# Expert rows moved by indirect DMA through DRAM tables instead of one-hot matmuls

### What does this kernel compute?

```python
def moe_swiglu(h, w_router, b_router, w_gate, w_up, w_down):
    logits = jnp.einsum('bsd,de->bse', h, w_router) + b_router
    top_val, top_idx = lax.top_k(logits, TOP_K)                 # 2 of 8 experts
    top_w = jax.nn.softmax(top_val, axis=-1)
    gates = jnp.einsum('bsk,bske->bse', top_w, jax.nn.one_hot(top_idx, N_EXPERTS))
    y = jnp.zeros_like(h)
    for e in range(N_EXPERTS):
        y = y + gates[..., e:e + 1] * swiglu(h, w_gate[e], w_up[e], w_down[e])
    return y                                                    # D_FF = 2816
```

### What was edited?

Two tables in DRAM, of 8 experts by 256 rows of 1024 floats, are filled with zeros during the mixers of layers 0 and 1. After the routing VectorE computes for each token two row numbers (256 times the expert, plus the rank in it). GpSimd stores the normalised rows at these numbers with four indirect DMAs of 128 rows, waits for all four, and then, expert by expert, loads 128 contiguous rows into `S1`; TensorE transposes them (8 transposes of 128x128). The outputs are copied from PSUM to `y_next` by ScalarE and stored to the second table by GpSimd. After the last expert four indirect loads bring each token its two output rows, and VectorE forms the weighted sum. The one-hot matrices, their transposes, the gather and scatter matmuls, and VectorE's additions per expert go away. The store of an expert's outputs needs `y_next` free, which the wait on `s_moved` in `y_rows` keeps.

```diff
-        rows_hi = hT_hi[:, :, :].rearrange("p (t a) b -> p t (a b)", t=NT)
-        rows_lo = hT_lo[:, :, :].rearrange("p (t a) b -> p t (a b)", t=NT)
+        xg_dram = nc.dram_tensor("expert_rows", (NE * SEQ, D), f32, kind="Internal").ap()
+        yg_dram = nc.dram_tensor("expert_outputs", (NE * SEQ, D), f32, kind="Internal").ap()
...
+            def expert_rows():
+
+                pool.wait_ge(s_zero, 64)
+                pool.wait_ge(s_idx, 1)
+                pool.wait_ge(s_hrow, 1)
+                for c in range(2):
+                    for t in range(NT):
+                        nc.gpsimd.indirect_dma_start(
+                            out=xg_dram, out_offset=bass.IndirectOffsetOnAxis(ap=idx[:, 2 * c + t:2 * c + t + 1], axis=0),
+                            in_=ZU[:, t, D:2 * D], in_offset=None).then_inc(s_moved, 16)
+
+                pool.wait_ge(s_res, NT * (3 * DEPTH - 1))
+                pool.wait_ge(s_moved, 64)
+                pool.wait_ge(s_rounds, 1)
+                nr = pool.value_load(rounds[0:1, 0:1], min_val=1, max_val=2)
+
+                def held():
+
+                    nc.gpsimd.sem_inc(s_turn, 1)
+
+                def load(e, pr, r):
+                    nc.gpsimd.dma_start(S1[:, e, :], xg_dram[bass.ds(pr * (2 * SEQ) + r * P + SEQ * e, P), :]).then_inc(s_xe, 16)
+
+                def store(e, pr, r, q):
+                    pool.wait_ge(s_y, q * 2 + (e + 3))
+                    held()
+                    nc.gpsimd.dma_start(yg_dram[bass.ds(pr * (2 * SEQ) + r * P + SEQ * e, P), :],
+                                        y_next[:, e, :]).then_inc(s_moved, 16)
+
+                with pool.Fori(0, nr) as r:
+                    load(0, 0, r)
+                    with pool.Fori(0, NE // 2 - 1) as pr:
+                        q = pool.snap(r * (NE // 2) + pr)
+                        pool.wait_ge(s_gath, q * 2 + 1)
+                        held()
+                        load(1, pr, r)
+                        store(0, pr, r, q)
+                        pool.wait_ge(s_gath, q * 2 + 2)
+                        held()
+                        load(0, pool.snap(pr + 1), r)
+                        store(1, pr, r, q)
+                    pr = NE // 2 - 1
+                    q = pool.snap(r * (NE // 2) + pr)
+                    pool.wait_ge(s_gath, q * 2 + 1)
+                    held()
+                    load(1, pr, r)
+                    store(0, pr, r, q)
+                    store(1, pr, r, q)
+                pool.wait_ge(s_moved, nr * (16 * NE) + 64)
+                held()
+                for c in range(2):
+                    for t in range(NT):
+                        nc.gpsimd.indirect_dma_start(
+                            out=ZU[:, t, D * c:D * c + D], out_offset=None, in_=yg_dram,
+                            in_offset=bass.IndirectOffsetOnAxis(ap=idx[:, 2 * c + t:2 * c + t + 1], axis=0)).then_inc(s_back, 16)
...
                 gqa_rows(L)
+                for half in range(2):
+                    nc.gpsimd.dma_start((xg_dram, yg_dram)[L].rearrange("(n p) d -> p n d", p=P)[:, :, 512 * half:512 * half + 512],
+                                        zeros[:, :].unsqueeze(1).broadcast_to([P, NE * SEQ // P, 512])).then_inc(s_zero, 16)
...
-                    nc.gpsimd.memset(S1[:, :, :], 0.0).then_inc(s_added, 1)
+                    expert_rows()
...
-                ins = nc.scalar.activation(rows_hi[:, t, :], ZU[:, t, 0:D], ACT.Copy, scale=rstd[:, N_FFN + t:N_FFN + t + 1])
-            ins.then_inc(s_hrow_hi, 1)
+                ins = nc.scalar.activation(ZU[:, t, D:2 * D], ZU[:, t, 0:D], ACT.Copy, scale=rstd[:, N_FFN + t:N_FFN + t + 1])
+            ins.then_inc(s_hrow, 1)
...
-                nc.scalar.activation(ohT[:, e, :], ps[:, 7, 0:SEQ], ACT.Copy).then_inc(s_ohT, 1)
-                nc.scalar.activation(oT_hi[:, :, 0:P],
+                nc.scalar.activation(oT_hi[:, :, P * e:P * e + P],
                                      ps[:, 2 * e:2 * e + 2, :].rearrange("p b (k s) -> p (b k) s", k=4),
                                      ACT.Copy).then_inc(s_gath_hi, 1)
 
-            def y_hi(e, q):
+            def y_rows(e, q):
                 act.wait_ge(s_used, q * (11 * LOOP_UNITS) + (FFN0[1] + FFN_UNITS * (e + 1)))
-                nc.scalar.activation(oT_hi[:, :, P:2 * P],
-                                     ps[:, 2 * e:2 * e + 2, :].rearrange("p b (k s) -> p (b k) s", k=4),
-                                     ACT.Copy).then_inc(s_yhi, 1)
+                act.wait_ge(s_moved, q * 32 + (64 + 16 * e))
+                nc.scalar.activation(y_next[:, e, :].rearrange("p (b n) -> p b n", b=2), ps[:, 2 * e:2 * e + 2, :],
+                                     ACT.Copy).then_inc(s_y, 1)
...
-            link(V.tensor_scalar(RANKM, MASK, -1000.0, 1000.0, ALU.mult, ALU.add))
-            dve.wait_ge(s_hrow_hi, 1)
-            for t in range(NT):
-                ins = V.scalar_tensor_tensor(rows_lo[:, t, :], ZU[:, t, 0:D], rstd[:, N_FFN + t:N_FFN + t + 1],
-                                             rows_hi[:, t, :].bitcast(f32), ALU.mult, ALU.subtract)
-            ins.then_inc(s_hrow, 1)
-
+            dve.wait_ge(s_acc, c.rdy + 2)
+            rk = ps[:, acc_bank(c.acc + 1), 0:16].rearrange("p (t e) -> p t e", t=NT)
+            link(V.tensor_tensor(RB, rk, FIRST.unsqueeze(1).broadcast_to([P, NT, NE]), ALU.add))
+            link(V.tensor_tensor(PICK, OH12, RB.unsqueeze(1).broadcast_to([P, 2, NT, NE]), ALU.mult))
+            link(V.tensor_reduce(IDXF.rearrange("p (c t) -> p c t", c=2), PICK, AX, ALU.add))
+            V.tensor_copy(idx[:, :], IDXF).then_inc(s_idx, 1)
+            link(V.tensor_reduce(MX, ps[:, acc_bank(c.acc + 1), 16:24], AX, ALU.max))
+            link(V.tensor_scalar(NR, MX, float(P), 1.0, ALU.is_gt, ALU.add))
+            V.tensor_copy(rounds[:, :], NR).then_inc(s_rounds, 1)
...
-            def add_scattered(e, q, pr):
-                for n in range(4):
-                    t, hf = n // 2, n % 2
-                    dve.wait_ge(s_scat, q * 8 + (4 * e + n + 1))
-                    if n == 0:
-                        dve.wait_ge(s_added, q * 8 + (4 * e + 1))
-                    bk = (6, 7, 2 * e, 2 * e + 1)[n]
-                    dst = S1[:, t, 512 * hf:512 * hf + 512]
-                    gate = GATE[:, t, 2 * pr + e:2 * pr + e + 1] if isinstance(pr, int) else GATE[:, t, bass.ds(pr * 2 + e, 1)]
-                    V.scalar_tensor_tensor(dst, ps[:, bk, :], gate, dst,
-                                           ALU.mult, ALU.add).then_inc(s_added, 1)
...
+            dve.wait_ge(s_back, 64)
+            for t in range(NT):
+                ins = V.tensor_scalar(scratch[:, D * t:D * t + D], ZU[:, t, 0:D], W1[:, t:t + 1], None, ALU.mult)
+            link(ins)
+            for t in range(NT):
+                V.scalar_tensor_tensor(S1[:, t, :], ZU[:, t, D:2 * D], W2[:, t:t + 1], scratch[:, D * t:D * t + D],
+                                       ALU.mult, ALU.add).then_inc(s_comb, 1)
+            dve.wait_ge(s_comb, NT)
...
-            def gather(e, q, added):
-
-                pe.wait_ge(s_oh, q * 2 + (e + 1))
-                pe.wait_ge(s_added, added)
-                for t in range(NT):
-                    T.transpose(ps[:, 7, P * t:P * t + P], oh[:, t, :].bitcast(f32), ident[:, :])
+            def gather(e, q):
+
+                i = q * 2 + e
+                pe.wait_ge(s_xe, i * 16 + 16)
+                pe.wait_ge(s_y, i + 1)
                 for k in range(8):
-                    out = ps[:, 2 * e + k // 4, P * (k % 4):P * (k % 4) + P]
-                    for n in range(4):
-                        t, src = n // 2, (rows_hi, rows_lo)[n % 2]
-                        ins = T.matmul(out, src[:, t, P * k:P * k + P], oh[:, t, :], start=n == 0, stop=n == 3)
+                    ins = T.transpose(ps[:, 2 * e + k // 4, P * (k % 4):P * (k % 4) + P], S1[:, e, P * k:P * k + P],
+                                      ident[:, :])
                 ins.then_inc(s_gath, 1)
-
-            def scatter(e, q):
-
-                pe.wait_ge(s_ylo, q * 2 + (e + 1))
-                pe.wait_ge(s_ohT, q * 2 + 2)
-                for n in range(4):
-                    t, hf = n // 2, n % 2
-                    bk = (6, 7, 2 * e, 2 * e + 1)[n]
-                    for m, src in enumerate((oT_hi, oT_lo)):
-                        ins = T.matmul(ps[:, bk, :], ohT[:, e, P * t:P * t + P], src[:, 4 * hf:4 * hf + 4, P:2 * P],
-                                       start=m == 0, stop=m == 1)
-                    ins.then_inc(s_scat, 1)
...
-                gather(1, q, q * 8 + 1)
+                gather(1, q)
                 last_down(0, it)
                 expert_start(1, q, it)
-                scatter(0, q)
```

More of the change, by code:

```diff
@@ L144, in build @@
         iota = sb("iota", [P, P])
-        oh = sb("oh", [P, NT, P], f32r)
-        ohT = sb("ohT", [P, 2, SEQ], f32r)
+        idx = sb("idx", [P, 4], i32)
+        zeros = sb("zeros", [P, 512])
```

(116 more changed lines are left out.)

### Where does the old version spend its time?

How to read it: one execution, slowest core, us unless ns; L and a number is a source line. 1 busy time by engine, 2 the same in 40 slices (tenths; PEclk the granted TensorE clock), 3 DMA queues, 4 the chain that set the end, 5 groups by cost and what they waited for, 6 DMA issues and landing times.

```text
span 2031.2 us, 26738 instructions
## 1 busy us (share of the span) xinstructions
PE 1879.3 (93%) x8702; PEld 1513.9 (75%) x8702; DVE 1379.7 (68%) x1748; ACT 1112.8 (55%) x1636; POOL 153.8 (8%) x183
## 2 busy tenths in 40 slices
PE   5899998887999789999978869999999999999997
PEld 4687776776788677777767667877777777777775
DVE  4644555555455656455556458888888888888887
ACT  3444454343444444544434347777777777777775
POOL 2070003011000104300111010000000000000000
PEclk8999999988999989999988969999999999999999
DMA  8444424333555354434244229999999999999994
GB/s 287 157 135 136 159 90 134 125 125 101 189 187 186 124 192 145 146 124 146 82 147 156 73 76 357 326 357 325 355 327 354 327 354 328 355 327 355 328 354 163
DMA packets 302167, 442.26 MB, mean 218 GB/s; under 512 B 15216, under 2 KB 226032, under 8 KB 302096
## 3 DMA queue, kind: packets, MB, share of 16 engines
q1 hardware_dynamic: 294960, 422.63, 61.5%
q0 software_dynamic: 5392, 18.42, 3.1%
q10 hardware_dynamic: 1744, 0.27, 0.1%
HBM read 436.02 MB, written 5.24 MB: 217 GB/s over the span
## 4 chain that ended last, share of the span: by engine, by line
PE 87%; DVE 6%; ACT 3%; POOL 2%; DMA 1%; issue 1%; DVEq 0%; SPq 0%; ACTq 0%; POOLq 0%
PE ps L1482 26%; PE ps L1484 24%; PE ps L1483 24%; PE ps L1582 3%; PE ps L1602 3%; PE ps L1591 2%; PE ps L1829 2%; PE ps L1626 1%; DMA raw<-in_w_in_dram 1%; DVE w_lo L273 1%; PE ps L1549 1%; ACT w_hi L268 1%; PE ps L1840 1%; DVE E L1120 1%; PE ps L1562 1%
## 5 line engine op out<-in xcount | busy, mean ns | idle before, releaser
L273 DVE TENSOR_TENSOR w_lo<-raw,w_hi 128x1024 fp32r<-128x1024 f32 (+2 forms) x806 | 953.0, 1222 | 263.9 <-ACT w_hi L268 255.4
L268 ACT ACTIVATE w_hi<-raw 128x1024 fp32r<-128x1024 f32 (+2 forms) x806 | 806.9, 1047 | 299.0 <-PE ps L1484 287.9
L1482 PE MATMUL ps<-w_hi,oT_hi 128*128 128x512 f32 (+1 forms) x968 | 400.4, 414 | 20.5 <-DVE oT_lo L905 6.3
L1484 PE MATMUL ps<-w_hi,oT_lo 128*128 128x512 f32 (+1 forms) x968 | 384.2, 397 | 0.0
L1483 PE MATMUL ps<-w_lo,oT_hi 128*128 128x512 f32 (+1 forms) x968 | 382.8, 395 | 0.0
L1482 PE MATMUL ps<-w_hi,hT_hi 128*128 128x512 f32 (+1 forms) x752 | 305.4, 406 | 34.8 <-DVE w_lo L273 12.6
L1484 PE MATMUL ps<-w_hi,hT_lo 128*128 128x512 f32 (+1 forms) x752 | 299.6, 398 | 0.0
L1483 PE MATMUL ps<-w_lo,hT_hi 128*128 128x512 f32 (+1 forms) x752 | 299.4, 398 | 0.0
L1482 PEld LDWEIGHTS ps<-w_hi,oT_hi 128*128 128x128 f32 x968 | 185.6, 192 | 75.4 <-DVE w_lo L273 10.7
L1484 PEld LDWEIGHTS ps<-w_hi,oT_lo 128*128 128x128 f32 x968 | 185.4, 191 | 41.7
L1483 PEld LDWEIGHTS ps<-w_lo,oT_hi 128*128 128x128 f32 x968 | 186.4, 193 | 33.4
(11 more groups left out here) (209 smaller groups left out, 1641.5 us busy)
## 6 DMA issues: line engine op xcount, KB each, us to landing
raw<-in_moe_w_gate_dram SPq DMA_DIRECT2D x176, 512.0 KB, 4.9
raw<-in_moe_w_up_dram SPq DMA_DIRECT2D x176, 512.0 KB, 6.2
raw<-in_moe_w_down_dram SPq DMA_DIRECT2D x176, 512.0 KB, 4.7
raw<-in_w_in_dram SPq DMA_DIRECT2D x72, 512.0 KB, 4.6
raw<-in_mem_wkv_dram SPq DMA_DIRECT2D x32, 512.0 KB, 5.1
raw<-in_w_branch_dram SPq DMA_DIRECT2D x24, 512.0 KB, 4.6
raw<-in_w_in_dram SPq DMA_DIRECT2D x24, 480.0 KB, 6.9
raw<-in_dense_w_gate_dram SPq DMA_DIRECT2D x22, 512.0 KB, 4.0
```

The costliest lines, as they stand in the source:

```text
L268: nc.scalar.activation(w_hi[:, hi_slot(us), 0:w], raw_of(us), ACT.Copy).then_inc(s_hi, 1)
L273: nc.vector.tensor_tensor(w_lo[:, hi_slot(us), 0:w], raw_of(us), w_hi[:, hi_slot(us), 0:w].bitcast(f32), ALU.subtract).then_inc(s_lo, 1)
L1482: T.matmul(out, a_hi, b_hi, start=start, stop=False)
L1484: return T.matmul(out, a_lo, b_hi, start=False, stop=stop)
```

### How long did it take before?

| | |
|---|---|
| time, median of 3 runs | 2029.61 us (2020.08 to 2029.85) |
| span of the profiled execution | 2031.2 us |
| busy in it: PE | 1879.3 us (93%) |
| DVE | 1379.7 us (68%) |
| ACT | 1112.8 us (55%) |
| POOL | 153.8 us (8%) |
| chain that ended last: PE | 87% |
| DMA, mean over the span | 218 GB/s, 442.26 MB |

### What was predicted before the run?

TensorE's matmuls were taken to bound the expert stage. 2029.6 less 33 (loop), plus 8 (start), 12 (end), 4 (late weights) and 3 (zeroing) was put at about 2023 us; predicted 2022 us, range 2003 to 2044.

### What happened to the run time?

The kernel needs nearly the same time, 0.36% less.

The changed kernel took 2017.99 us (median of 20 runs, 2012.83 to 2028.4), the kernel before 2029.15 us in the same sessions (20 runs, 2013.68 to 2032.87). The ratio is 0.9964, 95% interval [0.9949, 0.9979]: faster by 0.36%, about 7.3 us (4.3 to 10.3). The medians differ by 11.2 us; the ratio is the better number, since the runs of each kernel are spread over 16 to 19 us.

What follows compares the result with a forecast made beforehand.

Steps and rivals of the forecast that it cites:

- TensorE sets the expert stage: Expert stage: nearly all the chain of waits is TensorE matmuls, so removing them shortens the end if weights keep up.
- 33 us out of the loop: Expert loop: 2.8 us saved per gather and 1.9 us per scatter, seven times each, about 33 us gained.
- The price of the eight transposes: Each expert's start: 8 added transposes at 0.11 us per 128-column operation take 0.9 us.
- 4 us for late weights: Expert loop: 1 MB more per expert needs 368 GB/s; if near the ceiling, weights come late, 4 us in all.
- the rival of a ceiling at 360 GB/s: Transfers cap the loop's gain at 20 us, head and tail cost 35 us: 2045 us; slower by over 0.5% had 0.24.
- the 369 GB/s that the forecast took for the ceiling: DMA rate of the best stretch before the change, at a share over 1, set against 368 GB/s needed.
- 3 us for zeroing two tables: Earlier stages, DMA at 3 to 5 tenths: zeroing two tables of 8.4 MB costs 3 us.
- 8 us more at the start: Ahead of the first expert: four indirect stores, their landing and one load in series, 8 us more, saved gather counted.
- 12 us more at the end: After the last expert: store, four indirect loads and weighted sum take some 18 us against 5.9, so 12 more.

Runs made afterwards that it cites:

- the five variants: Changed kernel with row split moved (0.9926), extra traffic doubled (1.0014), gather matmuls back (0.999) or end loads dropped (0.9924); kernel before with only the gather replaced (0.9975).

### Why was the prediction right, and where its terms were wrong?

The change was forecast at 2022 us, 7.6 us under the kernel before, with chances of 0.40 for faster by over 0.5%, 0.36 for within 0.5% and 0.24 for slower. It came out at 2017.99 us, faster by 0.36% (about 7.3 us, 4.3 to 10.3). Direction and size held; the outcome falls into the middle class, not into the one that was called likeliest. The forecast's own terms, 2029.6 - 33 + 8 + 12 + 4 + 3, come to 2023.6 us; the text rounded that to 2023 and forecast 2022.

The main cause of the outcome is that the change takes some 25 us out of the expert loop and puts 20 us of serial DMA round trips at its two ends. By the two traces, the seven periods from the first expert's split of its gathered rows to the eighth's fell from 713.4 to 690.5 us, and the last expert became 2.2 us shorter (25.1 us together), while the start grew from 18.1 to 24.8 us and the end from 15.0 to 28.7 us. With the gather half alone the kernel was 5.1 us faster, with the scatter half alone 2.0 us, which isn't clear of zero. With the last store's landing and the four indirect loads taken out of VectorE's way, the end took 14.1 us instead of 28.7.

- **TensorE sets the expert stage: right.** With 1 MB more traffic per expert and 3.4 us less per period (mean of the last six) no wait for a weight load appeared, and the gain followed TensorE's stream, up to the hand-over of the next point.
- **33 us out of the loop (2.8 us for a gather, 1.9 us for a scatter): too much, 25 us measured.** This step failed in its size: the matmuls taken out were counted as time gained in full. The price of the eight transposes was about right (0.9 us forecast, 1.04 measured). What was missed is that the long gather hid work of VectorE: two weight splits and the split of the gathered rows, 3.6 us in series, now end later than the last down product, TensorE's 2.8 us of work behind the transposes, and TensorE stands idle about 1 us at each boundary, 7.2 us over seven. With the split of the rows moved ahead of the second weight split, the period fell from 98.21 to 97.15 us and the ratio to before from 0.9964 to 0.9926 [0.9901, 0.9952]; the seven periods took 683.7 us instead of 690.5, most of the 8 us that were missing.
- **4 us for late weights, and the rival of a ceiling at 360 GB/s (20 us kept in the loop, 35 us lost at its ends): wrong.** The loop ran at 365 GB/s over 100 us, 366 with the split moved, and in neither did an engine wait for a weight load. With the traffic of GpSimd doubled it ran at 369, an expert took 0.34 us longer, and weights came late for 13.1 us in sum; so the 369 GB/s that the forecast took for the ceiling may be the limit of this stream, but the change stays just below it. The ends cost 20.4 us. In the trace of the kernel before, the rate fell to about 280 GB/s around gather and scatter while nothing waited for a weight load; that speaks for full buffers and not for a limit. The Trainium skill (DMA: Bandwidth & Descriptors, section Where 436 GB/s comes from) gives about 358 GB/s as one core's limit to DRAM, half of what two cores share; one core ran here, and its 365 to 369 GB/s lie above that share.
- **3 us for zeroing two tables: nothing, by the traces.** The first table is stored from 153.5 to 185.5 us. Two of ScalarE's weight splits, the 37th and the 49th of each kernel, stand on either side of it; first the kernel before, which has no such store, then the one after (start, us, engine, line, operation):

```profile
151.02 1.05 ACT L268 ACTIVATE w_hi<-raw 128x1024 fp32r<-128x1024 f32 x1
...
209.18 1.05 ACT L268 ACTIVATE w_hi<-raw 128x1024 fp32r<-128x1024 f32 x1
```

```profile
146.82 1.05 ACT L272 ACTIVATE w_hi<-raw 128x1024 fp32r<-128x1024 f32 x1
...
204.96 1.05 ACT L272 ACTIVATE w_hi<-raw 128x1024 fp32r<-128x1024 f32 x1
```

  That is 58.16 us before and 58.14 us after. The same stretch is 58.13 to 58.16 us in the profiles of the kernel before, the changed one and the five variants, and the one around the store of the second table (from the 205th split to the 217th) 57.45 to 57.49 us, whether the kernel has the store or not.
- **8 us more at the start: 6.7 us measured, right.** The four stores' landing and the load of the first expert's rows stand in series ahead of it (3.93 us of waiting, 3.63 us of load).
- **12 us more at the end: 13.7 us measured, right in mechanism, a little small.** From the copy of the last outputs to the first square of the sum it took 18.4 us, forecast about 18, against 5.9 before; the rest of the 13.7 us lies behind that. The store took 2.89 us to land, the four indirect loads 3.8 us to get to the last issue, and that one 6.25 us to land. The Trainium skill (DMA: Bandwidth & Descriptors, section Anatomy of one DMA — SWDGE (gpsimd) path) gives about 2.0 us and the bytes over 436 GB/s for one such transfer, which would be an estimated 3.2 us for 512 KB; the lone store (2.89 us) and the first load (3.63 us) are within 0.5 us of it, while the last of four loads in flight, at 6.25 us, is twice that.

So the sum was right in part by cancellation: 8 us too much gain in the loop, against 7 us for late weights and zeroing that did not come up. The two profiles differ by another 10.8 us ahead of the router. The zeroing doesn't explain it, as its two stretches are equal; four profiles of one and the same code spread over 6.4 us there, and what sets this spread stays open. The expert stage's 4.7 us lie within the timed 4.3 to 10.3.

### What carries over to other kernels?

Work that TensorE does between two stages may be hiding a hand-over of other engines: before taking it out, add up what VectorE and ScalarE have to finish in its shadow, in the order in which they do it; the gain ends where that sum begins. A detour through DRAM cost nothing that the traces show inside the long loop, where it was prefetched, and its whole latency at the loop's start and end: a store, a wait for all of it, and a gather were 14.6 us here, so the saving per turn has to be counted against it. A steady DMA rate beside a busy engine may be that engine's demand (325 to 357 GB/s here before, 356 to 365 after) and is no proof of a ceiling. A term for traffic in an earlier stage can be tested directly, by the time between two instructions on either side of it.

### What did the runs show that was not expected?

Stores of the zeros from on-chip memory to DRAM and the weight loads beside them moved 411 to 418 GB/s together for some 18 us (40 stretches of 3 us from 140 us on, after the change), and TensorE was busy 3.00 us of each of these six stretches:

```profile
GB/s 268 236 27 320 134 332 370 337 418 411 416 417 412 416 363 74 286 3 199 156 0 145 204 0 81 268 76 279 87 262 99 251 98 251 238 354 111 178 178 0
```

One indirect DMA of 128 rows of 4 KB kept GpSimd 0.94 to 1.16 us, with 0.3 us between two of them, so the four at the end held it 4.8 us.
